# Expert loop of a MoE encoder layer: bounded gather, scatter index copied earlier into two slots, pad numbers from bf16 matmuls

## What was changed

Three things are changed. The pad number, one f32 matmul of f32 rows before, is the sum of two bf16 matmuls (S, and the slot number 0 to 127). The gather gets a bound of S - 1, so that a slot whose number is S or more moves no row, and its buffer row keeps what it held; the gate of such a slot is 0. The scatter index has two slots, one for each stream, and its copy comes ahead of the wait for the previous scatter, as does the wait for the output rows.

```diff
-        pad_row, first_col = sb("pad_row", [1, P]), sb("first_col", [1, 6])
+        pad_row, first_col = sb("pad_row", [1, 2, P], BF16), sb("first_col", [1, 6], BF16)
...
-        idx_in, idx_out = sb("idx_in", [P, 2], I32), sb("idx_out", [P, 1], I32)
+        idx_in, idx_out = sb("idx_in", [P, 2], I32), sb("idx_out", [P, 2], I32)
...
-            nc.gpsimd.iota(pad_row[:, :], [[1, P]], base=S, channel_multiplier=0,
+            nc.gpsimd.memset(pad_row[:, 0, :], float(S)).then_inc(consts_ready, 1)
+            nc.gpsimd.iota(pad_row[:, 1, :], [[1, P]], base=0, channel_multiplier=0,
                            allow_small_or_imprecise_dtypes=True).then_inc(consts_ready, 1)
...
                 pool.indirect_dma_start(xg_rows[:, b, :], None, h_table[:, :],
-                                        bass.IndirectOffsetOnAxis(ap=idx_in[:, b:b + 1], axis=0)
-                                        ).then_inc(gathered[b], 16)
+                                        bass.IndirectOffsetOnAxis(ap=idx_in[:, b:b + 1], axis=0),
+                                        bounds_check=S - 1, oob_is_err=False).then_inc(gathered[b], 16)
...
             def scatter_rows(b, i, moved):
 
-                pool.wait_ge(scattered, 32 * i + 16 * b + 32)
-                pool.sem_inc(pool_pace, 1)
-                nc.gpsimd.tensor_copy(idx_out[:, :], frame[:, b, bass.ds(2 * i, 1)]).then_inc(idx_moved, 1)
+                nc.gpsimd.tensor_copy(idx_out[:, b:b + 1], frame[:, b, bass.ds(2 * i, 1)]).then_inc(idx_moved, 1)
                 pool.wait_ge(idx_moved, moved)
                 pool.sem_inc(pool_pace, 1)
                 pool.wait_ge(y_ready, 2 * i + b + 2)
                 pool.sem_inc(pool_pace, 1)
-                pool.indirect_dma_start(acc[:, :], bass.IndirectOffsetOnAxis(ap=idx_out[:, :], axis=0),
+                pool.wait_ge(scattered, 32 * i + 16 * b + 32)
+                pool.sem_inc(pool_pace, 1)
+                pool.indirect_dma_start(acc[:, :], bass.IndirectOffsetOnAxis(ap=idx_out[:, b:b + 1], axis=0),
                                         y_exp[:, b, :], None, compute_op=ALU.add).then_inc(scattered, 16)
...
-                nc.tensor.matmul(sbank[:, 8 * b:8 * b + 6], pad_row[:, :], first_col[:, :],
-                                 start=False, stop=True).then_inc(idx_full, 1)
+                for n in range(2):
+                    mm = nc.tensor.matmul(sbank[:, 8 * b:8 * b + 6], pad_row[:, n, :], first_col[:, :],
+                                          start=False, stop=(n == 1))
+                mm.then_inc(idx_full, 1)
```

## The computation

```python
    n = t * TOP_K                          # 1024 * 6 = 6144 filled slots, 64 experts
    counts = jnp.bincount(flat_e, length=N_EXPERTS)
    padded = (counts + EXPERT_BLOCK - 1) // EXPERT_BLOCK * EXPERT_BLOCK
    ...
    buf_tok = jnp.full((npad,), t, jnp.int32).at[dest].set(st)
    buf_gate = jnp.zeros((npad,), h.dtype).at[dest].set(sgate.astype(h.dtype))
    x_pad = jnp.concatenate([xf, jnp.zeros((1, d), xf.dtype)], axis=0)

    def expert_block(args):
        rows, g, e = args
        xb = x_pad[rows]
        hb = jax.nn.silu(xb @ wg[e]) * (xb @ wu[e])
        return (hb @ wd[e]) * g[:, None]
    ...
    routed = jnp.zeros((t + 1, d), h.dtype).at[buf_tok].add(yb.reshape(npad, d))[:t]
```

## Baseline

| | before |
|---|---|
| median of 3 runs (lowest, highest) | 2110.32 us (2107.08, 2111.03) |
| profiled execution | 2111.14 us, span 2109.4 us |
| granted clock of TensorE, mean | 0.967 |
| busy: PE, DVE, ACT, POOL | 91%, 53%, 38%, 22% |
| bytes moved by DMA | 363.03 MB |
| of these on the queue of the indirect DMAs | 79.70 MB |
| scatters (issue to landing) | 74, median 9.9 us |
| copies of the scatter index, first and last start | 1265.2 us, 2051.6 us |
| gathers (issue to landing) | 76, median 10.3 us |
| loads of gate or up weights (issue to landing) | median 8.9 us |

### One profiled run, no edit

The page is one execution under the profiler, slowest core; times in us unless marked ns, Lnnn a source line. Parts: engine busy times, 40 slices in busy tenths (PEclk is TensorE's granted clock), DMA queues, the critical chain, the costliest instruction groups (busy, mean ns, idle before and its releaser), DMA issues.

```text
span 2109.4 us, 27594 instructions
## 1 busy us (share of the span) xinstructions
PE 1928.7 (91%) x8296; PEld 1275.7 (60%) x8297; DVE 1125.6 (53%) x1925; ACT 811.5 (38%) x1369; POOL 457.9 (22%) x402
## 2 busy tenths in 40 slices
PE   5999999987998999999999979999999999999970
PEld 3464556564564458876673447777767777777750
DVE  6784526124453242105222667777767776777746
ACT  3014424233343102226002036666656566666542
POOL 7300001001001330000006113233323333333333
PEclk9999999999999999999999989999999999999995
DMA  6210000000024113121102189999999999999964
GB/s 202 80 40 21 1 21 21 0 1 1 1 100 160 40 40 120 60 105 40 40 11 110 60 342 369 373 328 355 371 374 332 369 335 352 368 334 329 348 163 166
DMA packets 100732, 363.03 MB, mean 172 GB/s; under 512 B 13644, under 2 KB 43456, under 8 KB 75712
## 3 DMA queue, kind: packets, MB, share of 16 engines
q1 hardware_dynamic: 77632, 278.33, 33.8%
q0 software_dynamic: 21888, 79.70, 14.8%
q10 hardware_dynamic: 1152, 4.19, 0.5%
HBM read 301.38 MB, written 60.82 MB: 172 GB/s over the span
## 4 chain that ended last, share of the span: by engine, by line
PE 60%; DMA 23%; DVE 5%; ACT 4%; issue 4%; POOL 1%; SPq 1%; POOLq 1%; DVEq 0%; ACTq 0%
DMA acc<-arena,idx_out 21%; PE psum L852 13%; PE psum L1189 7%; PE psum L1006 5%; PE psum L1209 4%; PE psum L1053 4%; PE psum L908 4%; PE psum L881 3%; PE psum L1104 3%; PE psum L940 3%; PE psum L1042 3%; PE psum L825 3%; PE psum L1083 2%; PE psum L1097 1%; PE psum L1065 1%
## 5 line engine op out<-in xcount | busy, mean ns | idle before, releaser
L1956 DVE TENSOR_TENSOR gu_lo<-gu_w,gu_hi 128x1024 fp32r<-128x1024 f32 x296 | 342.7, 1220 | 166.2 <-ACT gu_hi L1508 166.2
L1508 ACT CAST gu_hi<-gu_w 128x1024 fp32r<-128x1024 f32 x296 | 288.9, 1058 | 34.6 <-DVE arena L1858 32.9
L852 PE MATMUL psum<-arena 128*128 128x512 f32 (+1 forms) x640 | 282.7, 602 | 9.4 <-issue 3.2
L1209 PE MATMUL psum<-arena 128*128 128x512 f32 x592 | 273.7, 605 | 1.2 <-ACT arena L1531 1.2
L1189 PE MATMUL psum<-gu_hi,xgT_hi 128*128 128x512 f32 x592 | 239.4, 404 | 2.1 <-DVE xgT_lo L1946 2.1
L1189 PE MATMUL psum<-gu_lo,xgT_hi 128*128 128x512 f32 x592 | 232.5, 393 | 0.0
L1189 PE MATMUL psum<-gu_hi,xgT_lo 128*128 128x512 f32 x592 | 230.9, 390 | 0.0
L852 PEld LDWEIGHTS psum<-arena 128*128 128x128 f32 (+1 forms) x640 | 120.3, 190 | 163.8 <-issue 159.2
L1538 ACT COPY arena<-psum 128x1024 f32<-128x1024 f32 x74 | 75.1, 1015 | 289.0 <-PE psum L1209 160.4
L1643 DVE TENSOR_REDUCE negm<-psum 128x1 f32<-128x256 f32 (+7 forms) x128 | 84.1, 673 | 186.4 <-PE psum L912 186.2
L1209 PEld LDWEIGHTS psum<-arena 128*128 128x128 f32 x592 | 106.4, 189 | 109.1 <-issue 106.2
(11 more groups left out here) (264 smaller groups left out, 2888.7 us busy)
## 6 DMA issues: line engine op xcount, KB each, us to landing
gu_w<-in_exp_wg SPq DMA_DIRECT2D x65, 1024.0 KB
gu_w<-in_exp_wu SPq DMA_DIRECT2D x65, 1024.0 KB, 8.9
arena<-in_exp_wd SPq DMA_DIRECT2D x65, 1024.0 KB, 9.1
h_res<-arena SPq DMA_DIRECT2D x16, 512.0 KB, 2.6
arena<-h_res SPq DMA_DIRECT2D x16, 512.0 KB, 7.5
arena<-in_xkv SPq DMA_DIRECT2D x8, 1024.0 KB, 7.5
arena<-in_w_in SPq DMA_DIRECT2D x12, 512.0 KB, 6.1
arena<-in_x SPq DMA_DIRECT2D x8, 512.0 KB, 5.7
```

The costliest lines, as they stand in the source:

```text
L852: mm = nc.tensor.matmul(dst[0:m, HALF * half:HALF * half + HALF], w[:, k, c0:c0 + m], hT[:, k, HALF * half:HALF * half + HALF], start=(k = ...
L1209: mm = nc.tensor.matmul(wide[1][:, HALF * c:HALF * c + HALF], hT_exp[:, b, k, :], wd_w[b][:, k, HALF * c:HALF * c + HALF], start=(k == 0), ...
L1508: nc.scalar.copy(gu_hi[b][:, q // 2, U * (q % 2):U * (q % 2) + U], gu_w[b][:, q // 2, U * (q % 2):U * (q % 2) + U]).then_inc(gu_rounded, 1)
L1956: nc.vector.tensor_tensor(gu_lo[b][:, q // 2, cols_q], gu_w[b][:, q // 2, cols_q], gu_hi[b][:, q // 2, cols_q].bitcast(F32), ALU.subtract) ...
```

## Measured

Faster: a run takes 0.83% less time than it did.

The kernel after takes 2091.66 us (median of 5 runs, 2086.83 to 2094.61) against 2110.32 us before on the same chip: ratio 0.9917, 95% interval 0.9896 to 0.9937. It is faster by 18.7 us, and the forecast was 2092 us. From 1300 to 2000 us the granted clock is 1.00 in both profiles, so it has no part in what the loop gains. The 35 runs of the kernel before lie between 2097.48 and 2112.67 us, so a difference of 2 us is not to be read from single runs.

The account below looks back on a forecast made before the run. The prediction took the matmul engine in the expert loop as the bound. 15 us from the pad number plus 2 to 3 us of gather waits made about 18 us, giving 2092 us, range 2085 to 2101 us.

Parts of the forecast that it names:

- That the matmul engine is the bound, with scatters and gathers beside it: Expert loop: matmul engine sets the pace, about 10.8 us a block; scatter and gather close behind, but beside it.
- That 99 to 100% busy shows one bound: Expert loop: matmul engine busy 99 to 100 us of every 100, waits 2.9 us and 1.2 us, so it bounds.
- The pad number at 0.2 us a block, 15 us in all: Pad matmul in each block: two bf16 passes for one f32 matmul save 0.2 us, 15 us over 76 frames.
- Room in the scatter chain at 2 to 3 us, with perhaps 1 us in the tail: Scatter chain and gather queues: relief worth only 2 to 3 us of gather waits, perhaps 1 us in the tail.
- About 1 us off the gap from a landing to the next issue: Scatter chain: copying the index ahead takes about 1 us off each turn, whose gap was read as 1.85 us.
- mere relief: Gather queue: pad rows not fetched lighten full queues, worth little by itself, mattering as room.
- this way to the other side: GpSimd: bounds test lengthens gather descriptor work; 20 more blocks at 0.65 us give about 2123 us; slower overall 0.03.
- The turn of 11.4 us that I called the worst: Scatter chain: 11.4 us taken as its worst turn, near which it might stay for 20 more blocks.

## Review

### Why the prediction was right in its sum, and what it had wrong in the parts

**The main cause.** The gain needs two parts at once. The pad number, one f32 matmul before and two bf16 ones after, takes 0.13 us of the matmul engine's row of work in place of 0.31 us, and an undisturbed block takes 10.53 us in place of 10.75 us. The scatter index, copied ahead of the wait for the previous landing, makes the gap from landing to next issue 0.8 us in place of 1.4 us. With the pad number changed alone the kernel took 2106.2 us against 2106.45 us (ratio 0.9989, interval 0.9971 to 1.0007); with the index copied ahead alone 2103.01 us (0.9985); with both, and the gather as before, 2090.74 us (0.9916, 0.9891 to 0.9941), the same ratio as the full change (0.9917).

**That the matmul engine is the bound, with scatters and gathers beside it: half right, and the step that failed.** It was nearly a tie. The engine's own work is 10.75 us a block. The 74 scatters land after 9.1 us in the mean (6.0 to 11.4 us), and with at least 1.4 us to the next issue they need 10.5 us a turn. Where a landing takes 10 us, the turn is 11.4 us and the scatters fall behind; where it is short they catch up. With the bf16 pad number alone the engine needs 10.53 us and the scatters 9.2 + 1.4 = 10.6 us: the order is turned. With the index copied ahead too it is 9.55 + 0.8 = 10.4 us, and the engine is the bound again. I read 99 to 100% busy and waits of a few us as room in the others. The count of late blocks shows how little there was. Of 71 blocks in the middle of the loop 12 were late before the change and cost 5.2 us; with the pad number alone shortened 25 were late and cost 16.3 us, as much as the 16.1 us that the shorter blocks gave. The waits put down to gathered rows show only 9.8 us of it, but the starts show the rest: in that trace 22 transpositions of gathered rows began late, and each began 0.12 us after its gather had landed.

**Where the late rows come from.** GpSimd issues scatters and gathers in one program order. While it waits for a scatter's landing it issues no gather, and with the pad number alone changed the gathers went out 11.41 us apart in the stretch around 1505 us, while the matmul engine could have taken a block in 10.53 us. The Trainium skill, "DMA: Bandwidth & Descriptors", section "Anatomy of one DMA — SWDGE (gpsimd) path", says that DMA engines do not wait on semaphores, and that any such wait happens on the issuing sequencer before dispatch. The trace agrees: GpSimd sat idle for 6.15 us until the scatter's landing, and both issues, the next scatter's and the gather's, came after that.

**That 99 to 100% busy shows one bound: too weak as evidence.** With the pad number alone changed, the matmul engine still showed 96.8 to 99.8 us busy in each 100 us from 1300 to 2000 us, while 73 blocks took 784.7 us in place of the 768.5 us that they take without a late block, 2.1% more. The Trainium skill, "Perfetto Trace Analysis", section "Identifying the Most-Contended Engine", warns that matmul busy time is not a good measure of how close an engine is to its limit, because matmuls are pipelined, and names the share of peak FLOPs and the busy share of weight loads instead. The traces agree as to weight loads: from 1300 to 2000 us their busy time was 2.3% less with the pad number alone than with all three edits (492.3 against 503.8 us), and that of the matmuls only 1.3% less (689.5 against 698.8 us), while 73 blocks took 1.7% longer.

**The pad number at 0.2 us a block, 15 us in all: right in size, with a condition left out.** It is 0.22 us a block by the undisturbed blocks, 16.1 us in 73 of them. But it is paid out only where the scatters keep up: alone the same edit gave about 2 us. That the 13.4 us between otherwise equal kernels (784.6 and 771.1 or 771.3 us for 73 blocks, all with the index copied ahead) are near 73 times the 0.18 us of the pad stretch is chance: they are 16.1 us less 2.6 to 2.9 us for late blocks.

**Room in the scatter chain at 2 to 3 us, with perhaps 1 us in the tail: held for the full change.** Late blocks cost 5.2 us before and 2.9 us after, so 2.3 us are gone, and the stretch behind the last block is 0.9 us shorter. With the index copy and the bound, and the old pad number, no block was late and the kernel took 2104.02 us, ratio 0.9981, or 4 us less. I had said that the room matters because scatters will be asked for sooner, but gave this no number, and charged the 15 us to the pad number alone. The sum came out because the full change makes the room that the pad number needs; the same sum would have been 13 us too hopeful for the pad number by itself.

**About 1 us off the gap from a landing to the next issue: mis-sized.** It is 0.6 us as a rule (1.40 to 0.81 us, medians). I took one gap of 1.85 us for the usual one; its index copy took 0.64 us where the median is 0.18 us.

**The bound.** Fewer bytes were taken for mere relief, and beside the index copy they were worth nothing (0.9916 without, 0.9917 with). Without the index copy, they gave some room: with the new pad number, 73 blocks fell from 784.7 to 779.2 us and the ratio from 0.9989 to 0.996. With the old one, the bound alone cut the late blocks from 12 to 3. The traces put this room in the gathers more than in the scatters: with the new pad number a gather lands after 9.3 us in the mean in place of 9.6 us, a scatter after 9.1 us in place of 9.2 us. Both edits make gathered rows less late, and the index copy alone does enough of it.

**A bound that makes GpSimd slower and lengthens the kernel: this way to the other side did not come about.** A bounded gather does cost slightly more time on GpSimd: the idle time from its index copy to its issue rose from 56.1 to 60.7 us over 71 gathers, 0.06 us each. That is a tenth of what the index copy gives back. The turn of 11.4 us that I called the worst was not: the one that I had read, 10.03 us of landing and 1.85 us to the next issue, is 11.9 us.

### What to carry to other kernels

An engine at 99% busy with hardly a wait can still be tied with a chain beside it: compare that chain's own turn (the mean landing plus the shortest time to the next issue) with the engine's undisturbed block before the gain of a shorter instruction is written down, and change both if they are within a few per cent. The time from one start to the same start a block later shows late blocks that the listed waits understate. In a chain of transfers that must land one after another, everything that can be done before the landing belongs ahead of the wait, above all on an engine that issues other transfers in the same program. Test the parts of a change one by one and in pairs; here 2 us and 3 us alone made 18 us together.

### What the runs showed of the hardware that I had not expected

A gathered row beyond the bound still costs a packet. The indirect queue had 21888 packets with and without the bound; 3547 more of all packets were under 512 B (17191 against 13644), and 14.5 MB less were moved, which is 3542 rows of 4096 B. The median landing of a gather hardly changed (10.3 to 10.1 us with all three edits, 10.3 to 9.8 us with the bound alone), though more than a third of the 76 x 128 rows were no longer moved; the shortest one fell from 4.5 to 3.8 us with the bound alone.

A tiny f32 matmul (1 row by 6 columns) was not cheap: it is two records of 270 ns with weight loads of 184 ns each (medians), and took 0.31 us of the row of work, while two bf16 matmuls of the same shape have records of 168 ns and weight loads of 94 ns, and took 0.13 us.
